# Sliding-window scores on 64 contraction rows per key/value head, with heads issued in pairs

**Profiler page.** The page is one execution under the profiler, slowest core; times in us unless marked ns, Lnnn a source line. Parts: engine busy times, 40 slices in busy tenths (PEclk is TensorE's granted clock), DMA queues, the critical chain, the costliest instruction groups (busy, mean ns, idle before and its releaser), DMA issues.

```text
span 1521.6 us, 18355 instructions
## 1 busy us (share of the span) xinstructions
PE 1325.8 (87%) x6900; PEld 766.8 (50%) x6900; DVE 598.5 (39%) x1346; ACT 356.3 (23%) x791; POOL 273.1 (18%) x280
## 2 busy tenths in 40 slices
PE   5899899988898798898988989999889969997873
PEld 1446556555645454444444564565464645554441
DVE  4735532467625321433153352435782442221112
ACT  1412022555502111111202111154550211111111
POOL 0201200000101253332221030000010115333222
PEclk8999999999997799999998999999999869999997
DMA  8901220545565799999952122044306679999984
GB/s 291 324 2 56 101 83 33 215 168 179 179 243 221 289 326 374 410 407 403 361 181 108 56 83 100 2 166 167 111 1 224 236 285 386 400 399 404 403 337 144
DMA packets 99072, 336.80 MB, mean 221 GB/s; under 512 B 28834, under 2 KB 33570, under 8 KB 73736
## 3 DMA queue, kind: packets, MB, share of 16 engines
q1 hardware_dynamic: 74600, 305.52, 51.6%
q0 software_dynamic: 15072, 16.85, 4.9%
q10 hardware_dynamic: 9312, 13.24, 2.5%
HBM read 324.11 MB, written 28.98 MB: 232 GB/s over the span
## 4 chain that ended last, share of the span: by engine, by line
PE 76%; DVE 13%; ACT 4%; issue 4%; DMA 1%; POOL 1%; SPq 0%; POOLq 0%; DVEq 0%; ACTq 0%
PE bank L499 70%; PE bank L777 3%; PE bank L880 2%; DVE pr_r L2078 2%; ACT pr_r L1457 1%; DVE pr_r L2081 1%; DVE ht_r L1947 1%; DVE big L1688 1%; PE bank L614 1%; DVE mix_r L1961 1%; DVE pr_r L1732 1%; DVE small L1945 0%; DVE ht_r L1931 0%; DMA x_tok<-x_rows 0%; DVE big L1865 0%
## 5 line engine op out<-in xcount | busy, mean ns | idle before, releaser
L499 PE MATMUL bank<-big,pr_r 128*64 128x256 f32 (+2 forms) x3032 | 426.7, 400 | 44.1 <-DVE pr_r L2081 22.6
L499 PEld LDWEIGHTS bank<-big,pr_r 128*64 128x64 f32 (+1 forms) x3032 | 256.1, 152 | 184.2 <-issue 96.8
L499 PE MATMUL bank<-big,ht_r 128*128 128x512 f32 (+3 forms) x832 | 308.5, 557 | 1.9 <-ACT ht_r L1423 1.9
L499 PEld LDWEIGHTS bank<-big,ht_r 128*128 128x128 f32 (+1 forms) x832 | 144.7, 190 | 137.8 <-issue 126.6
L499 PE MATMUL bank<-big 128*128 128x256 f32 (+4 forms) x496 | 165.0, 469 | 23.2 <-DVE big L1872 6.6
L1603 POOL DMA_INDIRECT x_rows<-ht_r,slot_i x64 | 102.4, 1600 | 319.2 <-DVE ht_r L2084 299.7
L499 PEld LDWEIGHTS bank<-big 128*128 128x128 f32 (+2 forms) x496 | 89.5, 192 | 66.4 <-issue 30.1
L1457 ACT ACTIVATE pr_r<-bank 64x256 f32<-64x256 f32 x64 | 24.1, 377 | 405.2 <-PE bank L499 405.2
L2078 DVE TENSOR_TENSOR pr_r<-pr_r,bank 64x256 f32<-64x256 f32 x65 | 27.5, 423 | 220.3 <-ACT pr_r L1457 215.3
L2084 DVE SCALAR_TENSOR_TENSOR ht_r<-bank,mix_r,mod 128x512 f32<-128x512 f32 x65 | 48.8, 751 | 132.6 <-PE bank L499 132.6
L499 PE MATMUL bank<-ht_r,big 128*128 128x512 f32 x192 | 86.8, 616 | 1.4 <-ACT ht_r L1310 1.4
(11 more groups left out here) (293 smaller groups left out, 1259.1 us busy)
## 6 DMA issues: line engine op xcount, KB each, us to landing
big<-in_moe_w_gate_dram SPq DMA_DIRECT2D x59, 1024.0 KB, 16.6
big<-in_moe_w_up_dram SPq DMA_DIRECT2D x59, 1024.0 KB, 22.4
big<-in_moe_w_down_dram SPq DMA_DIRECT2D x59, 1024.0 KB, 25.8
big<-in_ada_w_dram SPq DMA_DIRECT2D x16, 3072.0 KB, 11.6
big<-in_w_in_dram SPq DMA_DIRECT2D x4, 3072.0 KB, 14.0
big<-in_w_out_dram SPq DMA_DIRECT2D x4, 2048.0 KB, 9.0
mod<-in_ada_b_dram SPq DMA_DIRECT2D x12, 512.0 KB, 10.1
x_tok<-in_moe_w_gate_dram SPq DMA_DIRECT2D x6, 1024.0 KB, 15.8
```

What stands on the lines that cost most here:

```text
L499: return nc.tensor.matmul(o, l, r, start=start, stop=stop)
```

**Starting point.**

| what | value |
|---|---|
| median of 3 runs | 1525.71 us (1522.44 to 1527.95) |
| span of the profiled execution | 1521.6 us |
| TensorE (PE) busy | 1325.8 us, 87% |
| VectorE (DVE) busy | 598.5 us, 39% |
| ScalarE (ACT) busy | 356.3 us, 23% |
| GpSimd (POOL) busy | 273.1 us, 18% |
| share of the chain that ended last: PE, DVE, ACT | 76%, 13%, 4% |
| first and last masking of a B tile (L1931) | 376.5 us and 1139.2 us |

**Reference program.**

```python
def swa_mixer(cols, positions, sink):
    G = SWA_HEADS // SWA_KV_HEADS
    q, k, v = jnp.split(cols, [SWA_HEADS * HEAD_DIM, (SWA_HEADS + SWA_KV_HEADS) * HEAD_DIM], axis=-1)
    q = rope(to_heads(q, SWA_HEADS), positions).reshape(B, SWA_KV_HEADS, G, nb, W, HEAD_DIM)
    kb = band_blocks(rope(to_heads(k, SWA_KV_HEADS), positions))
    vb = band_blocks(to_heads(v, SWA_KV_HEADS))
    s = jnp.einsum('bhgnqd,bhnkd->bhgnqk', q, kb).astype(jnp.float32) * HEAD_DIM ** -0.5
    s = jnp.where(valid, s, NEG_INF)
    m = jnp.maximum(jnp.max(s, axis=-1, keepdims=True), sink32)
    e = jnp.exp(s - m)
    p = e / (jnp.sum(e, axis=-1, keepdims=True) + jnp.exp(sink32 - m))
    o = jnp.einsum('bhgnqk,bhnkd->bhgnqd', p.astype(vb.dtype), vb)
```

**Patch.** The scores of B read only the 64 partitions of their key/value head, in queries and keys. The order of the heads becomes 0, 2, 1, 3 in pairs: for each query tile a head of the first and one of the second key/value head follow each other, and the list of steps hands out the scores of B two at a time. The zero fill of `qT_b` and its semaphore go.

```diff
-        kpe_ready, ktok_ready, qr_ready, ropeb_ready, ropec_ready, padded = (
-            sem(n) for n in "kpe_ready ktok_ready qr_ready ropeb_ready ropec_ready padded".split())
+        kpe_ready, ktok_ready, qr_ready, ropeb_ready, ropec_ready = (
+            sem(n) for n in "kpe_ready ktok_ready qr_ready ropeb_ready ropec_ready".split())
...
-        for h in range(NH):
+        for hp in range(2):
             for qt in range(NT):
-                outs.append(("b", h, qt, [len(maps)]))
-                maps.append(("b", h, qt, 0))
+                for g in range(2):
+                    outs.append(("b", 2 * g + hp, qt, [len(maps)]))
+                    maps.append(("b", 2 * g + hp, qt, 0))
...
-                while given < min(v[3][-1] + (5 if v[0] == "c" else 3), len(maps)):
+                ahead = v[3][-1] + (5 if v[0] == "c" else 3)
+                while given < min(ahead + (ahead > B_MAPS and (ahead - B_MAPS) % 2), len(maps)):
...
-                            mm(V.bank(f"S{n}")[:, lo:hi], qT_b[:, h, q], kT_b[:, keys]).then_inc(ready_v, 1)
+                            r = slice(64 * (h // 2), 64 * (h // 2) + 64)
+                            mm(V.bank(f"S{n}")[:, lo:hi], qT_b[r, h, q], kT_b[r, keys]).then_inc(ready_v, 1)
...
-                act.wait_ge(padded, l + 1)
...
-                done(g, "y11")
-                g.memset(qT_b, 0.0).then_inc(padded, 1)
```

**Effect.** Change in run time: +0.37%.

The changed kernel took 1530.76 us, median of 9 runs (1526.15 to 1536.1), against 1525.71 us before (9 runs): a ratio of 1.0037, 95% interval 1.0025 to 1.0050. By this ratio it is slower by about 5.6 us; the two medians alone lie 5.05 us apart. The profiled executions have spans of 1527.0 and 1521.6 us.

The account below looks back on a forecast made before the run. The prediction took TensorE and VectorE as nearly balanced where the change acts; gains of 2.5 us in the first layer and 1 us in the second, 3.5 us off 1525.7, gave 1522 us, range 1515 to 1528.

Parts of the forecast that it names:

- two products in different halves of the array's rows overlap: Mixer B's paired scores on TensorE: expected to overlap as the modulation products do, 0.12 us each instead of 0.44.
- TensorE saves 3.5 us per layer: Scores of mixer B, holding TensorE 8.8 us per layer: pairs save about 3.5 us after some loss at row-size changes.
- 2.5 us of it in the first layer and 1 us in the second come back at the end: Share of TensorE's saving in mixer B that shortens the kernel: 2.5 us first layer, 1 us second, where VectorE sets more pace.
- The bound that the forecast set for the first layer: VectorE's waits for TensorE, 2.4 us before output scaling and 2.5 before wide masking: at most 4.9 us can be returned.
- the zero fill on GpSimd, which goes away, was hidden: Zero fill of the queries on GpSimd: counted as hidden, so its removal adds no gain.
- The way to a slower end that was named: 64-row pairs do not overlap, 32 row-size switches drain the array at 0.2 us: adds 6 us, to 1532; slower 0.10.

**Why the prediction was wrong.**

The forecast was 1522 us, a gain of 3.5 us; the kernel took 1530.76 us, a loss of about 5.6 us. **The main cause is that the scores of mixer B, the sliding-window attention, are handed out two at a time on every engine.** With the pairs alone, and the products left on 128 zero-padded rows, the kernel took 1529.61 us, a ratio of 1.0035 to the kernel before; the whole change measured 1.0037 and 1.0034. With the new order of heads but single scores on 128 rows it was 1.0001.

- **That two products in different halves of the array's rows overlap: right.** In TensorE's timeline of the changed kernel a pair of 384-wide scores (x4) is followed by the next transposes 0.84 us later:

```profile
1130.05 0.83 PE L501 MATMUL bank<-big,pr_r 128*128 128x128 f32 x6
1130.82 0.92 PE L501 MATMUL bank<-big 64*128 64x384 f32 x4
1131.66 0.44 PE L780 MATMUL bank<-ident,ht_r 128*128 128x128 f32 x2
1131.94 0.28 PE L501 MATMUL bank<-big,pr_r 128*128 128x128 f32 x1
```

  Before, one such score alone took 0.64 us to the next transposes, so two take 1.28:

```profile
1127.02 0.83 PE L499 MATMUL bank<-big,pr_r 128*128 128x128 f32 x6
1127.69 0.81 PE L499 MATMUL bank<-big 128*128 128x384 f32 x2
1128.33 0.38 PE L777 MATMUL bank<-ident,ht_r 128*128 128x128 f32 x2
1128.55 0.83 PE L499 MATMUL bank<-big,pr_r 128*128 128x128 f32 x6
```

- **That TensorE saves 3.5 us per layer: mis-sized.** The changes between 64 and 128 rows take back part. In the same lines the two transposes behind a pair take 0.28 us instead of 0.22 and the six value passes ahead of it 0.77 instead of 0.67, 0.16 us per pair. A wide pair saves 1.28 - 0.84 - 0.16 = 0.28 us; a 256-wide one, 0.63 us against twice 0.43, saves 0.07. Four of each make some 1.4 us per layer, an estimate from these places.
- **That 2.5 us of it in the first layer and 1 us in the second come back at the end: wrong, and this is the step that failed.** Nothing came back: with the pairs kept, the kernel on 64 rows (1.0034, 1.0037) was no faster than on 128 (1.0035). The sum treated the change as one of TensorE's products and asked only how long VectorE waits for them. But all engines follow one list. With the scores in pairs, ScalarE does two exponentials before it copies the transposed probabilities of either tile; the second exponential needs VectorE's second masking and maximum; the value products need those copies, and VectorE needs the value products. TensorE's idle time behind those copies in this attention rose from 0 and 0.3 us in the two layers to 3.0 and 2.7 us. One pair of 256-wide tiles took 3.28 us where the two took 2.60 before, at a granted clock of 1.00 in both. Giving ScalarE alone its old order, with all else as changed, brought that pair to 2.61 us and the kernel to 1526.98 us, a ratio of 1.0011; on 128 rows the same edit went from 1.0035 to 1.0013. So by these ratios about two thirds of the loss is the order on ScalarE (by the medians, half on 64 rows and five sixths on 128). The bound that the forecast set for the first layer, 4.9 us that VectorE waited for TensorE, was also read too high: of that idle time 2.0 and 2.4 us, 4.4 in all, were waits for TensorE. That is not what made it fail.
- **The rest of the loss, some 0.1%,** remains when only TensorE and VectorE work in pairs; its cause was not tested. One candidate is the end of this attention, 0.65 us longer in each layer, 4.55 against 3.90 us: after the last masking six tiles wait for their scaling instead of five. Another is the clock. Averaged over all executions the mean granted clock was 0.954 before and with single scores, 0.951 to 0.952 with pairs. With ScalarE's old order it was still 0.952 on 64 rows and 0.953 on 128, so the gain of that order on 64 rows is not the clock's, but the rest may be.
- **That the zero fill on GpSimd, which goes away, was hidden: consistent.** The pairs with the fill (1.0035) and without it (1.0034, 1.0037) took the same time, though the products differ as well.
- **The way to a slower end that was named, row-size switches at an estimated 0.2 us: right in kind, not the cause here.** That way also had the pairs not overlapping, and they do. A 64-row product between 128-row ones costs 0.34 us, and with single 64-row scores the kernel's ratio was 1.0017. In pairs the overlap more than pays for the switches on TensorE (the 1.4 us above), and yet 64 rows in pairs and 128 rows in pairs take the same time.

What stays open: the traces place about 3 of the 5 us inside this attention. Some 1 us of that, in the second layer, is a stretch in which the granted clock stood at its lower level (1.2 GHz): it was 0.59 of full on average from 1124 to 1128 us, after four microseconds in which TensorE was busy for 2.55 us in pieces. It was there in both traces of the changed kernel, and the pair of tiles in it took 4.6 and 4.4 us, where the same pair of the first layer took 3.3 at the full clock. The two kernels with ScalarE's old order gained 0.2%, yet in their single traces this attention is hardly shorter (0.1 to 0.5 us over both layers): there the clock was low at its end instead, and on 64 rows the trace is of the slowest of eleven executions. So the gain is shown by the times and by the pair of tiles above, not by the length of the whole stage. Outside it the traces differ by such stretches too: by 323 us, where the program is still that of before, the pairs on 128 rows were already 1.5 us later. One trace per kernel can't tell which of these come with the change, so the remaining 2 us and the part that the clock has in them were not placed.

**What to carry to other kernels.**

When one list of steps drives all engines, a regrouping made for one engine is a reordering on each of them: before pricing the saved products, write out what each engine now does between two dependent steps. Let every engine have its own list if the buffers allow it. Two half-height products in different halves of the array pay on TensorE here because they stand next to each other; alone between full-height ones each costs more than it did padded. And an engine that shares the critical path with others gives back less than its saved time, here nothing measurable of some 1.4 us per layer.

**What the hardware showed beyond the expected.**

In this kernel a float32 product on 64 rows, standing alone among 128-row ones, is slower than the same product zero-padded to 128: 0.63 against 0.43 us for 256 columns, and 0.34 us in all with its neighbours. Two of them in different row halves took 0.63 us together, as long as one (the changed kernel, second layer, from the start of the scores to that of the transposes):

```profile
1128.25 0.70 PE L501 MATMUL bank<-big 64*128 64x256 f32 x4
1128.88 0.44 PE L780 MATMUL bank<-ident,ht_r 128*128 128x128 f32 x2
```

The granted clock fell to its lower level for a few microseconds at the same place in both traces of one kernel, after TensorE had worked in short pieces between waits (2.55 and 2.50 us of four). The Trainium skill's page "TensorE: Matmul & The Clock Gate", section "A second HAM failure mode: psum-queue depth-cycling", describes another kernel, in bf16, in which short idles between groups of products made the clock swing between its two levels. These traces agree with that, at 0.59 and 0.57 for the four microseconds that follow. In the kernel before, TensorE waited less at that place and the clock stayed at 1.00. But at the end of this attention the second trace of the changed kernel had waits of the same kind and kept 1.00, so no rule comes out of these rows.
